# Cross products moved into the diagonal packs, masks written by ScalarE, and a group norm's sum taken one slab earlier

### Which function is being tuned?

```python
a_cum = jnp.cumsum(a, axis=2)
seg = a_cum[:, :, :, None] - a_cum[:, :, None, :]
decay = jnp.exp(jnp.where(tril, seg, -jnp.inf))
scores = jnp.einsum("bcign,bcjgn->bcijg", Cc, Bc)
y_diag = jnp.einsum("bcijgr,bcjgrp->bcigrp", scores[..., None] * decay, xdt)
...
y = y_fwd + y_bwd + xs * D_skip
v = (y * jax.nn.silu(z)).reshape(bsz, l, SSD_GROUPS, d // SSD_GROUPS)
v = v * lax.rsqrt(jnp.mean(v * v, axis=-1, keepdims=True) + EPS)
```

### What does the change do?

The cross products of a pair of chunks are issued right behind the four diagonal products instead of one slab later, into other banks. Two of the four masks of the first pair that TensorE added by a matmul with the identity are written into the banks ahead of time by ScalarE, except in a layer's first group, where TensorE keeps all four. All six exponentials then follow in one step. The norm sum goes from behind slab 1 (bank 4) to behind the transposes of step 0, ahead of slab 1 (bank 0); VectorE's addition of the squares goes from the start of step 1 to step 0, behind that step's taps. At a layer's start ScalarE copies the raw gate before it copies the normalised high parts. On GpSimd's queue the loads of R are issued before the last parts of L's image are written. The hunks left out only rename semaphores.

```diff
...
@@ -256,7 +256,7 @@
         def masks_by(H, r):
 
             L, tile = divmod(H, NG)
-            return L * (6 * NG - 2) + 6 * tile + 4 * r
+            return L * (8 * NG - 4) + 8 * tile + 4 * r
 
         def seg_rows(c, d):
 
@@ -389,17 +389,25 @@
             for row, name, free in ((0, "ffn1_norm", v_out), (KD, "mix_norm", y_out), (2 * KD, "ffn2_norm", c_out)):
                 g_.dma_start(stage_rows(row, KD, 0), io[name].rearrange("l (t p) -> t l p", p=P)).then_inc(free, 16)
 
-            def seg_load(L, g):
+            def r_load(L, g):
 
                 H = L * NG + g
                 RB = mixer[L % 2][4]
                 need(pool, seg_ps, (H - 1) * EPG)
                 for c in range(2):
                     for d in range(2):
-                        rows, kinds = seg_rows(c, d), slice(d * KINDS, (d + 1) * KINDS)
                         pool.sem_inc(pool_passed, 1)
-                        pool.dma_start(f32(RB[rows, H % 2, :, :]).rearrange("p r w -> p (r w)"), r_rows[kinds, g, :, c, :]).then_inc(seg_in[H % 2], 16)
-                        pool.dma_start(f32(LB[rows, H % 2, :, :, :]).rearrange("p a r i -> p (a r i)"), l_rows[kinds, g, :, c, :]).then_inc(seg_in[H % 2], 16)
+                        pool.dma_start(f32(RB[seg_rows(c, d), H % 2, :, :]).rearrange("p r w -> p (r w)"),
+                                       r_rows[d * KINDS:(d + 1) * KINDS, g, :, c, :]).then_inc(seg_in[H % 2], 16)
+
+            def l_load(L, g):
+
+                H = L * NG + g
+                for c in range(2):
+                    for d in range(2):
+                        pool.sem_inc(pool_passed, 1)
+                        pool.dma_start(f32(LB[seg_rows(c, d), H % 2, :, :, :]).rearrange("p a r i -> p (a r i)"),
+                                       l_rows[d * KINDS:(d + 1) * KINDS, g, :, c, :]).then_inc(seg_in[H % 2], 16)
 
             def conv_spill(L, u):
 
@@ -416,7 +424,8 @@
                     if done_at[u][0] == g and done_at[u][1] < 2:
                         conv_spill(L, u)
                 if 2 <= g < NG:
-                    seg_load(L, g)
+                    r_load(L, g)
+                    l_load(L, g)
                 if norm:
                     pool.wait_ge(y2_ready, n * 2 + 2)
                     pool.sem_inc(pool_passed, 1)
@@ -454,18 +463,22 @@
                 for d in range(2):
                     pool.wait_ge(q_ready, L * 4 + 3 + d)
                     pool.sem_inc(pool_passed, 1)
-                    pool.dma_start(r_diag[d * KINDS + 1], by_pair(qlo, d)).then_inc(lo_out, 16)
+                    pool.dma_start(r_diag[d * KINDS + 1], by_pair(qlo, d)).then_inc(qlo_out, 16)
+                if L == 0:
+                    pool.wait_ge(image_set, 16 * 5)
+                pool.wait_ge(qhi_out, L * 32 + 32)
+                pool.wait_ge(qlo_out, L * 32 + 32)
+                r_load(L, 0)
+                r_load(L, 1)
                 pool.wait_ge(d_lo, L * 2 + 2)
                 for d in range(2):
                     pool.sem_inc(pool_passed, 1)
-                    pool.dma_start(l_to(3, d), by_chunk(dlo, d)).then_inc(lo_out, 16)
-                    pool.dma_start(x_to(3, d), x_from(dxlo, d)).then_inc(lo_out, 16)
-                pool.wait_ge(hi_out, L * 96 + 96)
-                pool.wait_ge(lo_out, L * 96 + 96)
-                if L == 0:
-                    pool.wait_ge(image_set, 16 * 5)
-                seg_load(L, 0)
-                seg_load(L, 1)
+                    pool.dma_start(l_to(3, d), by_chunk(dlo, d)).then_inc(dlo_out, 16)
+                    pool.dma_start(x_to(3, d), x_from(dxlo, d)).then_inc(dlo_out, 16)
+                pool.wait_ge(dhi_out, L * 64 + 64)
+                pool.wait_ge(dlo_out, L * 64 + 64)
+                l_load(L, 0)
+                l_load(L, 1)
                 for g in range(1, NG + 1):
                     group(L, g, g > 1)
 
@@ -680,7 +693,7 @@
                     elif e in (1, 3):
                         dst, src = bank[1 + 2 * e][:, :].rearrange("p (h i) -> p h i", h=HPG), bank[1 + 2 * e]
                     else:
-                        dst, src = M[:, r, e - 4, :, 5 - e, :], bank[2 + 4 * (e - 4)]
+                        dst, src = M[:, r, e - 4, :, 5 - e, :], bank[e]
                     a_.activation(dst, src[:, :].rearrange("p (h i) -> p h i", h=HPG), ACT.Exp).then_inc(e_ready, 1)
 
                 for t in range(8):
@@ -703,11 +716,9 @@
                     if gate:
                         step(t)
                         gate(t)
-                    if slabs and not ssd and t < 2:
+                    if slabs and not ssd and t == 1:
                         step(t)
-                        if t == 0:
-                            need(act, v_ready, G)
-                        a_.activation((tg if t == 0 else znew[:, 0])[:, :], bank[t][:, :], ACT.Copy).then_inc(raw_out, 1)
+                        a_.activation(znew[:, 0, :], bank[1][:, :], ACT.Copy).then_inc(raw_out, 1)
                     if slabs and not ssd and t == 2:
                         act.wait_ge(tgs_ready, L + 1)
                         a_.activation(tg[:, :], tg[:, :], ACT.Tanh, scale=0.5).then_inc(tg_ready, 1)
@@ -725,10 +736,14 @@
                             act.wait_ge(xt_ps, H * 2 + b + 1)
                             a_.activation(xT[:, 2 * b:2 * b + 2, :], bank[2 + b][:, :].rearrange("p (c f) -> p c f", c=2),
                                           ACT.Copy).then_inc(xt_ready, 1)
+                        if H % NG:
+                            act.wait_ge(xt_ready, H * 2 + 2)
+                            for d in range(2):
+                                mask(0, d)
                     if t == 1 and norm:
                         act.wait_ge(gst_ps, n + 1)
                         need(act, y2_ready, n * 2)
-                        a_.activation(rbc[:, :], bank[4][:, :], ACT.Ln, scale=1.0 / GF, bias=eps_t[:, 0:1]).then_inc(gln, 1)
+                        a_.activation(rbc[:, :], bank[0 if ssd else 4][:, :], ACT.Ln, scale=1.0 / GF, bias=eps_t[:, 0:1]).then_inc(gln, 1)
                         act.wait_ge(gln, n + 1)
                         a_.activation(rbc[:, :], rbc[:, :], ACT.Exp, scale=-0.5).then_inc(gr_ready, 1)
                     if ssd and t == 4:
@@ -752,11 +767,8 @@
                         a_.activation(xpad[:, t % 2, :, 2:2 + SEQ], bank[t % 2][:, :].rearrange("p (r t) -> p r t", r=2),
                                       ACT.Copy).then_inc(pad_ready, 1)
                     if ssd and t in (1, 3):
-                        for e in range(4):
+                        for e in range(EPR):
                             decay(t // 2, e)
-                    if ssd and t in (2, 4):
-                        for e in range(4, EPR):
-                            decay(t // 2 - 1, e)
                     if ssd and t == 2:
                         act.wait_ge(m_added, H * 4 + 2)
                         act.wait_ge(e_ready, H * EPG + EPR)
@@ -791,6 +803,9 @@
 
                 norm_root(L * 3 + 1)
                 dt_steps(L, 0)
+                act.wait_ge(slab_done, L * NSLAB + S_GROUP + 1 + RING)
+                need(act, v_ready, L * NG)
+                a_.activation(mixer[L % 2][0][:, :], bank[0][:, :], ACT.Copy).then_inc(raw_out, 1)
                 for k in range(KD):
                     act.wait_ge(nt_ready, L * KD + k + 1)
                     if k < KD - 1:
@@ -1116,10 +1131,6 @@
                     v_.tensor_tensor(part, part, zcur[:, :, request(r)], ALU.mult).then_inc(gated, 1)
 
                 for t in range(8):
-                    if t == 1 and norm:
-
-                        dve.wait_ge(gsq, n * 2 + 2)
-                        v_.tensor_tensor(sq[:, 0, :], sq[:, 0, :], sq[:, 1, :], ALU.add).then_inc(gsq_sum, 1)
                     if t == 2 and slabs and not ssd:
 
                         dve.wait_ge(raw_out, L * 2 + 2)
@@ -1162,6 +1173,9 @@
                             conv_tap_of(t - 4, k)
                         if k < len(taps):
                             unit_tap(*taps[k])
+                    if t == 0 and norm:
+                        dve.wait_ge(gsq, n * 2 + 2)
+                        v_.tensor_tensor(sq[:, 0, :], sq[:, 0, :], sq[:, 1, :], ALU.add).then_inc(gsq_sum, 1)
                     if slabs and not ssd and 0 < t < 7:
                         dt_steps(L, t)
                     if slabs or gate:
@@ -1392,28 +1406,26 @@
 
                     need(pe, m_added, H * 4 + r * 2)
                     need(pe, e_ready, H * EPG + r * EPR)
-                    by_act = 2 if r else 1 if H % NG else 0
+                    by_act = r or H % NG
                     if by_act:
                         pe.wait_ge(mask_set, masks_by(H, r))
                     for c in range(2):
                         for d in range(2):
-                            rows, masked = seg_rows(c, d), c >= 2 - by_act
+                            rows = seg_rows(c, d)
```

(53 more changed lines are left out.)

### What does the profiler show before the change?

How to read it: one execution, slowest core, us unless ns; L and a number is a source line. 1 busy time by engine, 2 the same in 40 slices (tenths; PEclk the granted TensorE clock), 3 DMA queues, 4 the chain that set the end, 5 groups by cost and what they waited for, 6 DMA issues and landing times.

```text
span 2909.1 us, 34457 instructions
## 1 busy us (share of the span) xinstructions
PE 2869.3 (99%) x12914; PEld 2315.9 (80%) x12914; DVE 1867.6 (64%) x2387; ACT 1310.2 (45%) x1805; POOL 139.5 (5%) x237
## 2 busy tenths in 40 slices
PE   7999999999999999999999999999999999999998
PEld 5888877777778888888888888777777788888887
DVE  5444479999997654444554436889999866554445
ACT  5322256666664434222342224566676534442223
POOL 1000001110001000000000000100100010000000
PEclk9999999999999999999999999999999999999999
DMA  6333233333335433333333333333333463333332
GB/s 194 97 97 95 81 93 100 106 101 96 104 91 180 110 102 94 96 98 96 94 104 99 94 100 95 91 92 90 103 103 96 116 180 92 95 108 95 101 90 84
DMA packets 532024, 301.88 MB, mean 104 GB/s; under 512 B 17039, under 2 KB 521751, under 8 KB 531895
## 3 DMA queue, kind: packets, MB, share of 16 engines
q1 hardware_dynamic: 511888, 261.65, 31.8%
q0 software_dynamic: 17296, 37.29, 4.3%
q10 hardware_dynamic: 2711, 1.21, 0.2%
HBM read 280.54 MB, written 19.53 MB: 103 GB/s over the span
## 4 chain that ended last, share of the span: by engine, by line
PE 83%; ACT 0%; issue 0%; DMA 0%; POOL 0%; DVE 0%; ACTq 0%
PE bank L1270 78%; PE bank L1425 2%; PE bank L1461 1%; PE bank L1401 0%; PE bank L1416 0%; PE bank L1477 0%; PE bank L1469 0%; PE bank L1408 0%; PE bank L1502 0%; DMA LB<-l_image 0%; ACT hhi L800 0%; PE bank L1305 0%; PE bank L1321 0%; POOL RB L401 0%; ACT o_tm L866 0%
## 5 line engine op out<-in xcount | busy, mean ns | idle before, releaser
L1270 PE MATMUL bank<-uhi,whi 128*128 128x512 f32 x1952 | 767.9, 393 | 13.4 <-DVE ulo L938 11.2
L877 DVE TENSOR_TENSOR wlo<-wraw,whi 128x1024 fp32r<-128x1024 f32 x496 | 605.9, 1223 | 266.8 <-ACT whi L505 256.8
L1270 PE MATMUL bank<-hhi,whi 128*128 128x512 f32 x1952 | 767.9, 393 | 2.2 <-ACT tg L710 2.2
L1270 PE MATMUL bank<-ulo,whi 128*128 128x512 f32 x1952 | 761.0, 390 | 0.0
L1270 PE MATMUL bank<-hlo,whi 128*128 128x512 f32 x1952 | 760.7, 390 | 0.0
L1270 PE MATMUL bank<-hhi,wlo 128*128 128x512 f32 x1952 | 760.5, 390 | 0.0
L1270 PE MATMUL bank<-uhi,wlo 128*128 128x512 f32 x1952 | 760.5, 390 | 0.0
L505 ACT ACTIVATE whi<-wraw 128x1024 fp32r<-128x1024 f32 x496 | 521.5, 1054 | 422.6 <-PE bank L1270 405.7
L1270 PEld LDWEIGHTS bank<-uhi,whi 128*128 128x128 f32 x1952 | 367.0, 188 | 101.3 <-issue 11.7
L1270 PEld LDWEIGHTS bank<-hhi,whi 128*128 128x128 f32 x1952 | 366.8, 188 | 89.8 <-issue 11.7
L1270 PEld LDWEIGHTS bank<-uhi,wlo 128*128 128x128 f32 x1952 | 367.0, 188 | 77.4
(11 more groups left out here) (212 smaller groups left out, 1902.3 us busy)
## 6 DMA issues: line engine op xcount, KB each, us to landing
wraw<-in_ffn_w_up SPq DMA_DIRECT2D x179, 512.0 KB, 3.8
wraw<-in_w_in SPq DMA_DIRECT2D x160, 512.0 KB, 4.0
wraw<-in_ffn_w_down SPq DMA_DIRECT2D x64, 512.0 KB, 3.8
wraw<-in_ssd_w_out SPq DMA_DIRECT2D x32, 512.0 KB, 4.4
wraw<-in_ffn_w_down SPq DMA_DIRECT2D x32, 384.0 KB, 3.3
y_spill<-yz POOLq DMA_DIRECT2D x16, 512.0 KB, 3.3
yraw<-y_spill POOLq DMA_DIRECT2D x32, 256.0 KB, 3.9
wraw<-in_conf_w_out SPq DMA_DIRECT2D x16, 512.0 KB, 4.5
```

The source lines that it names most:

```text
L877: v_.tensor_tensor(wlo[:, t % RING, :], wraw[:, t % RING, :], f32(whi[:, t % RING, :]), ALU.subtract).then_inc(lo_ready, 1)
L1270: ins = t_.matmul(out, a[:, slot, w], b[:, at + k, :], start=start and k == 0 and a is whi and b is hi, stop=stop and k == nk - 1 and a is ...
```

### How fast was the old version?

| what | value |
|---|---|
| time, median of 3 runs | 2915.68 us (2913.25 to 2916.3) |
| the profiled execution | 2910.87 us |
| its span in the profile | 2909.1 us |
| TensorE busy | 2869.3 us (99%) |
| VectorE busy | 1867.6 us (64%) |
| ScalarE busy | 1310.2 us (45%) |
| granted TensorE clock | 0.996 |
| the groups of layer 0, 462 to 895 us | TensorE 433.00, VectorE 398.13, ScalarE 280.58 busy of 433.00 us |
| one group, 677.21 to 731.35 us | TensorE 54.14, VectorE 50.75, ScalarE 36.13 busy of 54.14 us |
| TensorE waits for the tanh of the raw gate (line 710) | 4.4 us in 2 waits |
| TensorE waits before the diagonal products (line 1401) | 2.7 us for nothing the profile shows, 1.1 us for the load of LB |
| a cross pair (line 1416): start of the slab matmul before it, of the pair, of the slab matmul after it | 738.50, 738.82, 739.25 us |
| slab matmuls in a row: starts 738.04, 738.27, 738.50 us | 0.23 us apart |
| two masks on TensorE (line 1408): start, and start of the next slab matmul | 732.69, 733.26 us |

### What was predicted before the run?

TensorE, never waiting in the groups, was the bound engine; the change would make it wait in a ring with VectorE. 14 x 2.65 = 37 us lost, 9 or 10 saved: 27 us more, 2943 us, range 2928 to 2956.

### Did it help?

Change in run time: +1.3%.

| | before | after |
|---|---|---|
| time, median | 2915.24 us (4 runs, 2913.25 to 2916.3) | 2952.35 us (4 runs, 2950.76 to 2953.93) |
| ratio after / before | | 1.0128, 95% interval 1.0111 to 1.0146 |
| span of the profiled execution | 2909.1 us | 2952.2 us |
| TensorE busy, matmuls | 2869.3 us, 12914 | 2875.4 us, 12886 |
| mean granted TensorE clock | 0.996 | 0.988 |

A forecast was written before the change was run, and what follows sets the result against it.

The forecast's parts named there:

- a ring: VectorE's product after slab 1, its work until the next group's addition, norm sum, slab 1, product again: 56.8 us a group.
- Its length, 56.8 us: Per group: VectorE's part 49.97 us, norm sum 0.94, slab 1 5.57, about 0.3 between engines; 54.14 before.
- VectorE's part: VectorE's stretch from the product to the addition's end: 52.03 us, 49.97 without the split (1.14) and exponentials' wait (0.92).
- 14 groups at 2.65 us each: Seven groups of each layer have the norm sum and each lose 2.65 us: 37 us in all.
- the savings would be about 1 us in a group: On TensorE: two masks fewer, about 0.46 us, and cross pairs no longer alone, about 0.3 us each.
- 9 or 10 us at the layers' starts and ends: Savings: up to 4.4 us at raw gate, 2 or 3 at L's first loads, about 1 per layer's first and last group.
- The way to the other side: VectorE far enough ahead to finish the addition in time, TensorE's savings counting in full: 2894 us; unlikely, faster given 0.06.

### Why was the prediction right, and what it left out?

The main cause of the loss: the norm sum was put ahead of slab 1 in TensorE's program, while VectorE's addition that it needs stayed behind seven convolution taps. TensorE waits for it 14 times, 38.7 us in all, and after most of these waits runs its next matmuls at the lower of its two clocks (granted 0.50). With the addition alone moved ahead of the taps the kernel took 2893.23 us against 2952.35, and 2912.24 for the kernel before beside it. With only the norm sum moved, and the rest as before, the kernel took 2978.07 us, 66 more than the kernel before, so the other parts of the change save time. The spans of the profiles add up: from the kernel with the addition ahead of the taps (2892.0) to the changed one (2952.2) are 60.2 us, of which 38.7 are the waits and 20.8 the busy time that the same 12886 matmuls took longer (2854.6 against 2875.4 us).

- **That the new order closes a ring, and that a ring cannot be hidden: right.** The first sight of it was a late arrival of 2.5 us (the addition done at about 728.3 us, TensorE there at 725.74). The argument that made it a loss in every group was that the product after slab 1, VectorE's work up to the addition, the norm sum and slab 1 follow each other in a circle, so that VectorE cannot catch up by running ahead. With three of the seven taps taken out of the circle TensorE's wait in a group fell from 3.32 to 1.35 us, 2.0 less for three taps of 0.66 us each, and with all of them out TensorE's own work set the pace again.
- **Its length, 56.8 us: right as far as it went.** With the clock held up by idle matmuls (12 in each wait, their result read by nobody) the group took 56.56 us. VectorE's part was forecast as 49.97 us and measured 49.86.
- **The clock: left out.** The sum took slab 1 and the norm sum at the pace of a TensorE that never waits; from the norm sum to the last matmul of slab 1 that is 6.28 us. After a wait of 3.3 us they took 7.84, with the granted clock at 0.50 for about 3 us. The changed group took 58.19 us instead of 56.8, and in the whole kernel the fallen clock accounts for nearly all of the 20.8 us that the same matmuls took longer than with the addition ahead of the taps (mean granted clock 0.988 against 0.996).
- **14 groups at 2.65 us each: too much, and this hid most of the missing clock.** The forecast charged every group with the full ring. But in a layer's first such group VectorE was not yet late and TensorE waited only 0.34 and 0.82 us, and the second and the last waited 2.7 to 2.8; the 14 waits are 38.7 us and not 14 x 3.32 = 46.5, 7.8 less. The ring of 56.56 instead of 56.8 us takes off another 3.4. So 20.8 us were missing and about 11 were too many, which leaves about 10, and the time lies 9 us above the forecast. The direction and the mechanism were right; that the error in the total is this small is in part luck.
- **That the savings would be about 1 us in a group and hidden behind the ring: right in kind, a little too high.** With the ring undone (the addition ahead of the taps) a group took 53.40 us against 54.14, 0.74 us less; 0.17 of the rest is a new wait of the norm sum for the tanh of slab 0, which now has to leave that bank first. A cross pair alone cost 0.62 us of TensorE (0.75 from matmul to matmul around it in place of 0.23, and 0.10 more to the next); behind the diagonal products it adds 0.23 (0.67 for both packs against 0.44 for one).
- **9 or 10 us at the layers' starts and ends: the raw gate was right, the rest mixed.** The raw gate's 4.4 us went. The waits before the first diagonal products shrank only from 3.8 to 2.4 us; in the profile of the kernel with the addition ahead of the taps, whose loads are the same, there is none, so how much the loads gained differs from run to run. A loss of 4.3 us, 2.16 in each layer's last group, was not foreseen: there ScalarE computes the gate of slab 1 ahead of the norm's logarithm, and slab 2 now needs the bank that this logarithm reads. ScalarE's timeline in the changed kernel shows the order:

```profile
863.54 0.69 ACT L823 ACTIVATE mix<-bank,hbias 128x512 f32<-128x512 f32 x1 [6.73 <-PE bank L1284]
864.25 1.28 ACT L746 ACT_TABLE_LOAD   x1
865.54 0.69 ACT L746 ACTIVATE rbc<-bank,eps_t 128x512 f32<-128x512 f32 x1
```

TensorE's next slab starts right behind it:

```profile
866.33 0.77 PE L1284 MATMUL bank<-uhi,whi 128*128 128x512 f32 x1 [2.16 <-issue]
```

- **The way to the other side, 2894 us if the addition were done in time: not what the change did, but the sum was good.** With the addition ahead of the taps the kernel took 2893.23 us, 19 us less than the kernel before beside it; the forecast of this case was 22 less. By the profiles TensorE's busy time fell by 14.7 us of these (2869.3 to 2854.6), which is what the other parts of the change took off its work; the rest is waits.

### What carries over to other kernels?

When work moves earlier on an engine that never waits, look for what it needs on the other engines at the new place, and follow the order of those programs too: an input that stood behind some 5 us of other work, in a loop that closes over two engines, was paid here in every turn after the first, although VectorE stood idle for 7.19 us of each group. Such a loop's length is a sum of rows (one engine's stretch from its start to the needed result, plus the other's from there back), and it can be compared with the present period before anything is built. A wait on TensorE can cost more than itself: here 3.3 us of standing cost another 1.6 us at the lower clock, and idle matmuls put into the wait gave that part back.

### What did the hardware show that was not expected?

The clock fell late, and the length of a wait alone did not tell whether it would. Behind the norm sum's waits of 0.9 to 1.4 us, with the addition in the middle of the taps, it stayed at 1.00 each time in the slab behind. Behind each of the changed kernel's eight waits of 3.3 us it fell: in the group shown above it stayed at 1.00 until the wait was over and stood at 0.50 in the next 2.7 us of work, in which the matmuls came 0.43 us apart in place of 0.23. Between these lengths it went both ways. In the kernel with the addition ahead of the taps, slab 2 of layer 0's last group waited 2.16 us, and the 3.00 us of work that began 0.8 us later ran at 0.50; in the changed kernel the norm sum of layer 1's last group waited 2.66 us, and the clock behind it stayed at 1.00. The first two lines are from the former kernel, the last two from the latter:

```profile
833.44 0.47 PE L1284 MATMUL bank<-uhi,whi 128*128 128x512 f32 x1 [2.16 <-issue]
834.20:837.20 3.00, 3.00 (x8) 2.33 (x8) 0.69 (x1) 2.99 (x7) 0.00 (x0) 0.50 0.36 108
2308.64 1.12 PE L1492 MATMUL bank<-sq,ones 128*128 128x512 f32 x2 [2.66 <-DVE sq L1178]
2310.00:2313.00 3.00, 3.00 (x14) 2.45 (x14) 3.00 (x6) 0.17 (x1) 0.00 (x0) 1.00 0.62 166
```

What decides between the two is not shown. Twelve matmuls in each wait whose result nobody reads (3.02 us) made the kernel 12 to 15 us faster.
